# Interleaving the x-tile norms with the first projection steps, and loading the residual x tiles early

## The chip, the cores and the metric

The kernel runs on all 8 cores of one Trainium2 chip. Each core takes one half (2048 tokens) of one of the four sequences; the cores don't exchange data. The metric is the device time in microseconds (us) of the slowest core. Lower is better.

## What is computed

One decoder layer. The first part is a norm, one wide projection whose columns feed a gated convolution (`a`) and a gated chunk mixer (`bo`), and an output projection with a residual; the second is a cross-attention into a short memory, again with a residual, and a final norm.

```
h = rms_norm(x, norm_mix_g)
gb, gc, xa, za, u, v, zb = split(h @ w_in)          # 7 x 1024 columns
a  = gb * causal_dwconv3(gc * xa) * silu(za)
bo = gelu(u) * chunk_gating(layernorm(gelu(v))) * silu(zb)
x  = x + concat(a, bo) @ w_out
q  = rms_norm(x, norm_x_g) @ w_q;  k, vv = rms_norm(mem) @ w_kv
x  = x + (softmax(q k^T / 16) vv) @ w_xo
out = rms_norm(x, norm_final_g)
```

## The kernel before

A small program object (`Prog`) keeps one list of operations per engine, in the order in which the Python code emits them, and turns reads and writes of named keys into semaphore waits. Nothing reorders them later: **each engine runs its own list from top to bottom**, and an instruction that waits holds up all that stands behind it on that engine.

**Front stage.** The 16 x tiles (128 tokens each) are normed and transposed into `hT` by `norm_T_tile` (L320). One tile is a chain over five engines: SP loads x; ScalarE takes the square and its sum (L329, "the square"); GpSimd makes the reciprocal root (L331, L334); VectorE scales (L341, "the scaling"); TensorE makes 8 transposes (L345, called T here, T0 to T15 by tile, and one before them for the two halo tokens); ScalarE copies them from PSUM to `hT` (L356, "the copy"). The copy is put off by one tile (`pend`, `flush`).
Four tiles are one token group `tg`. Once the four tiles of a group are there, the first column block (j = 0) is computed for it, 32 matmuls of 512 columns at L391 in four runs of eight: gc and xa (`step_gcxa`, L457), za (`step_za`, L476) and gb (`step_gb`, L481). After gc, ScalarE copies the result (L460); after xa, VectorE multiplies (L468); after za, ScalarE takes the SiLU (L478); after gb, VectorE runs the three taps (L486, L490) and two products (L494, L496). The loop is at L589 to L604. For group 0 two short halo matmul runs (L400) are added. The two memory tiles follow (L607).

**Middle stage.** The 50 or so other column blocks of `w_in`, with `hT` complete.

**Second stage.** `s1_pe(tt)` (L650) is the output projection of one tile of 128 tokens, 32 matmuls at L655. The first two, `EARLY_S1 = 2`, stand among the last steps of the middle stage. Then comes `P.barrier` (L667): every engine but TensorE waits for the last operation that each engine has been given before that point. Behind it GpSimd loads `w_xo` in two halves (L687). Both halves name the keys of `hT` as written, so the second load waits until the first has landed. SP loads the final gain and the residual x tiles (L711). Then a pipeline of generators (`tile_gen`, L700; the loop L803 to L812) takes tile after tile through: residual add (L713), square (L718), root on GpSimd (L692, L695), scaling (L721), 8 transposes (L726), q (L736), scores (L748), values (L758, L763), division (L766, L769), 8 transposes (L776), `w_xo` (L785), final norm. `s1_pe(2)` stands between L763 and L776 of tile 0.

## Time and profile before

| | |
|---|---|
| median of 2 runs | 878.93 us (878.41 to 879.46) |
| profiled execution, its own time | 879.92 us |
| its span, slowest core (core 6) | 878.3 us (the eight cores: 867.7 to 878.3) |
| TensorE matmul busy | 738.4 us, 84% of the span |
| VectorE, ScalarE, GpSimd busy | 39%, 31%, 18% |
| chain that ended last | TensorE 74%, VectorE 9%, DMA 6% |

All rows are of core 6, whose span ends last. The page gives for each engine the busy time; the timeline gives start, duration and, in brackets, how long the engine had stood idle before and on whom it waited. The granted clock of TensorE is given as a share of 2.4 GHz: 1.00 is 2.4 GHz and 0.50 is 1.2 GHz. Matmul ends are modelled, so a run of matmuls is best measured from its start to the start of what follows.

### The profile page before, as it was taken

How to read it: one execution, taken by the hardware profiler on the slowest of the kernel's cores; microseconds unless marked ns; L12 is line 12 of the kernel's file. 1: busy time of each engine (PE TensorE's matmuls, PEld its weight loads, DVE VectorE, ACT ScalarE, POOL GpSimd, SP SyncE). 2: the span in 40 equal slices, each digit the busy share in tenths (PEclk: the TensorE clock that was granted, in tenths of full speed). 3: DMA queues.
4: the chain of work that ended last, by engine and by line, in shares of the span. 5: the costliest groups of instructions: out<-in, count | busy, mean ns of one | idle time of the engine just before them, and what ended most of it. 6: DMA issues, size and time to landing. Idle time of an engine off the chain costs nothing.

```text
span 878.3 us, 14637 instructions; the slowest of 8 cores (867.7 to 878.3 us)
## 1 busy us (share of the span) xinstructions
PE 738.4 (84%) x5000; PEld 400.6 (46%) x5000; DVE 343.9 (39%) x742; ACT 270.7 (31%) x511; POOL 160.1 (18%) x307
## 2 busy tenths in 40 slices
PE   0655678999899999899999999089899999989984
PEld 0322233544444444344545454065555565555562
DVE  1334325034643554200566664233343333344322
ACT  2444401212111111233666664032322232222231
POOL 2411121011111111111555543100000000010000
PEclk9966679899999999999999999589999999999997
DMA  9996055033575553663225210611112111112101
GB/s 214 203 208 145 1 49 49 1 36 33 76 93 72 78 48 36 84 85 37 26 25 50 25 14 1 162 32 49 49 58 69 68 49 50 49 49 96 49 26 48
DMA packets 75624, 56.86 MB, mean 65 GB/s; under 512 B 60320, under 2 KB 64416, under 8 KB 75552
## 3 DMA queue, kind: packets, MB, share of 16 engines
q0 software_dynamic: 67056, 27.60, 27.1%
q1 hardware_dynamic: 8496, 28.34, 9.8%
q8 instruction: 41, 0.67, 0.3%
q14 instruction: 31, 0.25, 0.1%
HBM read 75.13 MB, written 8.39 MB: 95 GB/s over the span
## 4 chain that ended last, share of the span: by engine, by line
PE 74%; DVE 9%; DMA 6%; issue 5%; ACT 4%; POOL 1%; SPq 1%; DVEq 0%; ACTq 0%; POOLq 0%
PE ps L391 40%; PE ps L655 13%; PE ps L736 7%; PE ps L785 7%; DMA sb_regB<-w_in 3%; DVE sb_regB L490 2%; PE ps L758 2%; ACT sb_regB L752 2%; DVE sb_regB L494 2%; DMA sb_regA<-w_xo 2%; DMA sb_mixT<-x 1%; DVE sb_regB L789 1%; ACT sb_regB L329 1%; PE ps L527 1%; PE ps L444 1%
## 5 line engine op out<-in xcount | busy, mean ns | idle before, releaser
L391 PE MATMUL ps<-sb_regA,sb_regB 128*128 128x512 bf16 x1792 | 408.1, 386 | 22.5 <-DVE sb_regB L494 11.1
L391 PEld LDWEIGHTS ps<-sb_regA,sb_regB 128*128 128x128 bf16 x1792 | 173.0, 98 | 234.5 <-issue 40.8
L655 PE MATMUL ps<-sb_wout,sb_mixT 128*128 128x512 bf16 x512 | 114.8, 383 | 0.0
L381 POOL DMA_DIRECT2D sb_regB<-w_in x56 | 51.0, 913 | 259.5 <-PE ps L391 252.2
L655 PEld LDWEIGHTS ps<-sb_wout,sb_mixT 128*128 128x128 bf16 x512 | 49.3, 98 | 57.9 <-issue 2.3
L468 DVE TENSOR_TENSOR sb_regB<-ps,sb_regB 128x512 bf16<-128x512 f32 x32 | 22.1, 690 | 118.7 <-PE ps L391 118.7
L736 PE MATMUL ps<-sb_regB 128*128 128x128 bf16 x1024 | 63.0, 225 | 1.5 <-DVE sb_regB L729 1.5
L718 ACT ACTIVATE sb_regB<-sb_regB 128x1024 bf16<-128x1024 f32 x16 | 16.9, 1057 | 152.1 <-DVE sb_regB L713 152.1
L460 ACT ACTIVATE sb_regB<-ps 128x512 bf16<-128x512 f32 x32 | 19.1, 597 | 143.5 <-PE ps L391 143.5
L438 ACT ACTIVATE sb_regB<-psT,sb_regB 128x128 bf16<-128x128 bf16 x128 | 48.1, 456 | 48.1 <-POOL sb_regB L433 48.1
L736 PEld LDWEIGHTS ps<-sb_regB 128*128 128x128 bf16 x1024 | 61.1, 101 | 1.7 <-issue 1.7
L345 PE MATMUL psT<-sb_ident,sb_regB 128*128 128x128 bf16 x152 | 17.5, 286 | 52.0 <-DVE sb_regB L341 49.1
L785 PE MATMUL ps<-sb_regA,sb_regB 128*128 128x512 bf16 x256 | 59.6, 387 | 1.3 <-ACT sb_regB L779 1.3
L692 POOL TENSOR_SCALAR sb_regB<-sb_regB 128x1 f32<-128x1 f32 x32 | 6.1, 190 | 278.1 <-ACT sb_regB L718 158.0
L510 DVE TENSOR_TENSOR sb_mixT<-sb_mixT,sb_regB 128x512 bf16<-128x512 bf16 x32 | 13.6, 425 | 98.6 <-ACT sb_regB L508 98.6
L490 DVE SCALAR_TENSOR_TENSOR sb_regB<-sb_regB,sb_convw 128x512 bf16<-128x512 bf16 x64 | 48.1, 751 | 7.0 <-DVE sb_regB L490 0.5
L713 DVE TENSOR_TENSOR sb_regB<-ps,sb_regB 128x512 f32<-128x512 f32 x32 | 21.9, 690 | 58.9 <-DMA sb_regB<-x 37.4
L789 DVE TENSOR_TENSOR sb_regB<-ps,sb_regB 128x512 f32<-128x512 f32 x32 | 22.1, 691 | 56.2 <-PE ps L785 56.2
L758 PE MATMUL ps<-sb_Vt,sb_regB 128*128 128x256 bf16 x128 | 21.5, 270 | 25.4 <-ACT sb_regB L752 25.4
L494 DVE TENSOR_TENSOR sb_regB<-ps,sb_regB 128x512 bf16<-128x512 f32 x32 | 22.1, 692 | 47.7 <-PE ps L391 45.5
L345 PEld LDWEIGHTS psT<-sb_ident,sb_regB 128*128 128x128 bf16 x152 | 13.3, 128 | 56.9 <-issue 56.9
L785 PEld LDWEIGHTS ps<-sb_regA,sb_regB 128*128 128x128 bf16 x256 | 24.8, 100 | 29.3 <-issue 3.9
(80 smaller groups left out, 703.5 us busy)
## 6 DMA issues: line engine op xcount, KB each, us to landing
sb_regB<-w_in POOLq DMA_DIRECT2D x56, 256.0 KB, 4.9
sb_mixT<-x SPq DMA_DIRECT2D x16, 512.0 KB, 9.7
sb_regB<-x SPq DMA_DIRECT2D x16, 512.0 KB, 4.3
out<-sb_regB SPq DMA_DIRECT2D x16, 512.0 KB, 2.9
sb_wout<-w_kv POOLq DMA_DIRECT2D x4, 1024.0 KB, 35.4
sb_wout<-w_out POOLq DMA_DIRECT2D x4, 1024.0 KB, 9.1
sb_regB<-w_q POOLq DMA_DIRECT2D x2, 1024.0 KB, 9.6
sb_regA<-w_xo POOLq DMA_DIRECT2D x2, 1024.0 KB, 10.9
```

The lines of the kernel that those rows point to most:

```text
L345: P.pe(lambda e, kc=kc: e.transpose(out=psT[tb][:, kc * 128:(kc + 1) * 128], in_=hn[:, h3, kc * 128:(kc + 1) * 128], identity=ident[:]), r ...
L381: lambda e, slot=slot, col=col: e.dma_start(out=wblk[:, slot, :, :], in_=w_in_v[:, :, col:col + 128]),
L391: P.pe(lambda e, k=k, b=b: e.matmul(out=psf[b][:, :], lhsT=wblk[:, slot, k, :], rhs=hT[:, k, 2 + tg * 512:2 + (tg + 1) * 512], start=(k == ...
L438: P.act(lambda e, ck=ck: e.activation(out=Abf[:, par, ck, :], in_=psT[tb][:, ck * 128:(ck + 1) * 128], func=AF.Identity, scale=rs4[:, par, ...
L468: P.dve(lambda e: e.tensor_tensor(out=ybuf[:, jy, 2 + tg * 512:2 + (tg + 1) * 512], in0=psf[b2][:, :], in1=gcs[:, p2, :], op=ALU.mult), re ...
L490: P.dve(lambda e, kk=kk: e.scalar_tensor_tensor(out=ccv[:, p2, :], in0=ybuf[:, jy, tg * 512 + kk:tg * 512 + kk + 512], scalar=convw[:, j * ...
L494: P.dve(lambda e: e.tensor_tensor(out=gbc[:, p2, :], in0=psf[b][:, :], in1=ccv[:, p2, :], op=ALU.mult), reads=[("ps", b), ("ccv", p2)], wr ...
L655: P.pe(lambda e, cg=cg, jc=jc: e.matmul(out=psf[B[cg]][:, :], lhsT=mixT[:, jc, r0:r0 + 128], rhs=wout[:, jc, cg * 512:(cg + 1) * 512], sta ...
L736: P.pe(lambda e, c=c, k=k, bq=bq: e.matmul(out=psf[bq][:, (c % 4) * 128:(c % 4 + 1) * 128], lhsT=wq[:, k, c * 128:(c + 1) * 128], rhs=Tb[: ...
L758: P.pe(lambda e, h=h, mt=mt: e.matmul(out=psf[B[h // 2]][:, (h % 2) * 256:(h % 2 + 1) * 256], lhsT=Eb[:, sl, mt, h, :], rhs=Vt[:, mt, h * ...
L785: P.pe(lambda e, cg=cg, k=k: e.matmul(out=psf[B[cg]][:, :], lhsT=Tb[:, sl, k, :], rhs=wxo[:, k, cg * 512:(cg + 1) * 512], start=(k == 0), ...
L789: P.dve(lambda e, cg=cg: e.tensor_tensor(out=x1[:, xl, cg * 512:(cg + 1) * 512], in0=psf[B[cg]][:, :], in1=x1[:, xl, cg * 512:(cg + 1) * 5 ...
```

## The change

It has three parts.

1. In the front stage a helper `xtile(tt)` emits one tile's norm. Tiles 0 to 3 are emitted as before. Then for each group the four tiles of the next group are emitted one by one between the steps of this group: a tile, gc and xa, a tile, za, a tile, gb, a tile.
2. The load of the first four residual x tiles (`x1_load`) is emitted ahead of the barrier. Their buffers now lie where the norm's scratch and two constants lay (`LATE_KEYS`), so each load waits only for the last users of those. `REGB` grows by 1152 elements to make room.
3. `EARLY_S1` becomes 3: `s1_pe(2)` is emitted ahead of the barrier, behind the end of the middle stage.

```diff
-REGB = 33024
+REGB = 34176
...
+        X1_OFF = ar.off
+        hn = ar.alloc([3, 1024], BF16)
+        sqj = ar.alloc([2, 1024], BF16)
+        gmixb = ar.alloc([1024], F32)
+        wsb = ar.alloc([8, 128], BF16)
+        trilb = ar.alloc([128], BF16)
+        LATE_END = ar.off
+        LATE_KEYS = [("hn", i) for i in range(3)] + [("sqj", q) for q in range(2)] + ["gmixb", "wsb", "trilb"]
...
+        NX1 = 4
+        ar.off = X1_OFF
+        x1 = ar.alloc([NX1, 1024], F32)
...
+        def xtile(tt):
+            pend.append(norm_T_tile(x_d[tt * 128:(tt + 1) * 128, :], None, "gmixb", hT, 2 + tt * 128, 0, 128,
+                                    [("hT", tt // 4)], gfull=gmixb))
+            flush(1)
+            if tt == 1:
+                load_block_upto(5)
+
+        for tt in range(4):
+            xtile(tt)
+        flush(0)
         for tg in range(4):
-            for tt in range(4 * tg, 4 * tg + 4):
-                pend.append(norm_T_tile(x_d[tt * 128:(tt + 1) * 128, :], None, "gmixb", hT, 2 + tt * 128, 0, 128,
-                                        [("hT", tg)], gfull=gmixb))
-                flush(1)
-                if tt == 1:
-                    load_block_upto(5)
+            steps = [lambda tg=tg: step_gcxa(bi, bi + 1, 0, tg), lambda tg=tg: step_za(bi + 2, 0, tg),
+                     lambda tg=tg: step_gb(bi + 3, 0, tg), None]
+            for k in range(4):
+                if tg < 3:
+                    xtile(4 * (tg + 1) + k)
+                if steps[k] is not None:
+                    steps[k]()
             flush(0)
-            step_gcxa(bi, bi + 1, 0, tg)
-            step_za(bi + 2, 0, tg)
-            step_gb(bi + 3, 0, tg)
...
+        def x1_load(tt):
+            xl = tt % NX1
+            r0 = tt * 128
+            extra = LATE_KEYS if tt < NX1 else []
+            P.dma("sp", "x1s%d" % xl, lambda e: e.dma_start(out=x1[:, xl, :], in_=x_d[r0:r0 + 128, :]),
+                  writes=[("x1", xl, 0), ("x1", xl, 1)] + extra)
+
-        EARLY_S1 = 2
-        for t_ in range(EARLY_S1):
+        EARLY_S1 = 3
+        for t_ in range(NX1):
+            x1_load(t_)
+        for t_ in range(2):
             s1_pe(t_)
             advance()
         while active:
             advance()
+        s1_pe(2)
 
         P.barrier(exempt=("pe",))
...
-            P.dma("sp", "x1s%d" % xl, lambda e: e.dma_start(out=x1[:, xl, :], in_=x_d[r0:r0 + 128, :]), writes=X1K)
+            if tt >= NX1:
+                x1_load(tt)
```

TensorE, front stage, before: the `psT<-sb_ident` rows are the transposes (8 per tile), the 512-column rows the runs gc, xa, za, gb, the 2-column rows the halo.

```order
L345 MATMUL psT<-sb_ident,sb_regB 128x128 x40
L391 MATMUL ps<-sb_regA,sb_regB 128x512 x8
L400 MATMUL ps<-sb_regA,sb_regB 128x2 x8
L391 MATMUL ps<-sb_regA,sb_regB 128x512 x8
L400 MATMUL ps<-sb_regA,sb_regB 128x2 x8
L391 MATMUL ps<-sb_regA,sb_regB 128x512 x16
L345 MATMUL psT<-sb_ident,sb_regB 128x128 x32
L391 MATMUL ps<-sb_regA,sb_regB 128x512 x32
```

The same place in the changed kernel, whose line numbers are a few higher (L351 transposes, L397 matmul runs, L406 halo).

```order
L351 MATMUL psT<-sb_ident,sb_regB 128x128 x48
L397 MATMUL ps<-sb_regA,sb_regB 128x512 x8
L406 MATMUL ps<-sb_regA,sb_regB 128x2 x8
L397 MATMUL ps<-sb_regA,sb_regB 128x512 x8
L406 MATMUL ps<-sb_regA,sb_regB 128x2 x8
L351 MATMUL psT<-sb_ident,sb_regB 128x128 x8
L397 MATMUL ps<-sb_regA,sb_regB 128x512 x8
L351 MATMUL psT<-sb_ident,sb_regB 128x128 x8
L397 MATMUL ps<-sb_regA,sb_regB 128x512 x8
L351 MATMUL psT<-sb_ident,sb_regB 128x128 x16
L397 MATMUL ps<-sb_regA,sb_regB 128x512 x16
```

Four tiles in one block of 32 transposes have become one tile before gc, one behind xa, one behind za, one behind gb.

ScalarE, the same place, before: from the last two copies of group 0 (L356) to the copies of group 1; L460 is behind gc, L464 behind its halo, L478 the SiLU behind za, L329 the square.

```order
L356 ACTIVATE sb_regA<-psT 128x8x128 x2
L460 ACTIVATE sb_regB<-ps 128x512
L464 ACTIVATE sb_regB<-ps 128x2
L478 ACTIVATE sb_mixT<-ps 128x512
L329 ACTIVATE sb_regB<-sb_mixT 128x1024 x2
L356 ACTIVATE sb_regA<-psT 128x8x128
L329 ACTIVATE sb_regB<-sb_mixT 128x1024
L356 ACTIVATE sb_regA<-psT 128x8x128
L329 ACTIVATE sb_regB<-sb_mixT 128x1024
L356 ACTIVATE sb_regA<-psT 128x8x128 x2
```

And in the changed kernel (L335 square, L362 copy, L466 behind gc, L470 halo, L484 SiLU).

```order
L362 ACTIVATE sb_regA<-psT 128x8x128 x2
L335 ACTIVATE sb_regB<-sb_mixT 128x1024
L466 ACTIVATE sb_regB<-ps 128x512
L470 ACTIVATE sb_regB<-ps 128x2
L335 ACTIVATE sb_regB<-sb_mixT 128x1024
L362 ACTIVATE sb_regA<-psT 128x8x128
L484 ACTIVATE sb_mixT<-ps 128x512
L335 ACTIVATE sb_regB<-sb_mixT 128x1024
L362 ACTIVATE sb_regA<-psT 128x8x128
L335 ACTIVATE sb_regB<-sb_mixT 128x1024
L362 ACTIVATE sb_regA<-psT 128x8x128 x2
L335 ACTIVATE sb_regB<-sb_mixT 128x1024
```

The second tile's square now stands behind the copy of gc, and the third tile's square behind the SiLU of za.

TensorE at the start of the second stage, before: L655 is `s1_pe(1)`, the last L444 is the end of the middle stage, and from L726 on it is tile 0.

```order
L655 MATMUL ps<-sb_wout,sb_mixT 128x512 x32
L444 MATMUL ps<-sb_regB 128x128 x8
L726 MATMUL ps<-sb_ident,sb_regB 128x128 x8
L736 MATMUL ps<-sb_regB 128x128 x64
```

And in the changed kernel (L669 output projection, L450, L749, L759 for L655, L444, L726, L736).

```order
L669 MATMUL ps<-sb_wout,sb_mixT 128x512 x32
L450 MATMUL ps<-sb_regB 128x128 x8
L669 MATMUL ps<-sb_wout,sb_mixT 128x512 x32
L749 MATMUL ps<-sb_ident,sb_regB 128x128 x8
L759 MATMUL ps<-sb_regB 128x128 x64
```

The third output projection has moved from between L763 and L776 of tile 0 to in front of tile 0's first transposes. On VectorE the scalings follow the same interleaving, the second tile's behind the product of xa and the fourth tile's behind the two products of gb. On GpSimd the four `w_kv` loads have moved from behind tile 3's root to behind tile 7's.

## Rows read from the trace of the kernel before

**Rows 1.** Windows: busy us (count) of PE, PEld, DVE, ACT, POOL; clock, DMA, GB/s.

```profile
54.70:77.30 22.60, 13.74 (x64) 6.70 (x64) 8.71 (x10) 9.32 (x14) 4.06 (x8) 0.65 1.09 210
124.00:534.00 410.00, 392.30 (x2094) 186.98 (x2092) 179.83 (x511) 136.01 (x286) 97.92 (x169) 0.99 0.41 47
549.60:569.40 19.80, 0.04 (x1) 0.07 (x2) 4.17 (x7) 1.15 (x2) 2.35 (x4) 0.55 0.68 166
```

**Rows 2.** Timeline of TensorE, front stage: start us, duration us, what, [idle before].

```profile
29.89 1.01 PE L345 MATMUL psT<-sb_ident,sb_regB 128*128 128x128 bf16 x8 [1.16 <-DVE sb_regB L341]
32.22 3.57 PE L391 MATMUL ps<-sb_regA,sb_regB 128*128 128x512 bf16 x8 [1.32 <-ACT sb_regA L356]
35.85 2.03 PE L391 MATMUL ps<-sb_regA,sb_regB 128*128 128x512 bf16 x8
...
54.69 9.70 PE L391 MATMUL ps<-sb_regA,sb_regB 128*128 128x512 bf16 x32 [1.32 <-ACT sb_regA L356]
67.13 1.01 PE L345 MATMUL psT<-sb_ident,sb_regB 128*128 128x128 bf16 x8 [2.74 <-DVE sb_regB L341]
...
72.88 1.01 PE L345 MATMUL psT<-sb_ident,sb_regB 128*128 128x128 bf16 x8 [2.94 <-DVE sb_regB L341]
75.01 1.01 PE L345 MATMUL psT<-sb_ident,sb_regB 128*128 128x128 bf16 x8 [1.12 <-DVE sb_regB L341]
77.34 8.63 PE L391 MATMUL ps<-sb_regA,sb_regB 128*128 128x512 bf16 x32 [1.32 <-ACT sb_regA L356]
88.71 0.61 PE L345 MATMUL psT<-sb_ident,sb_regB 128*128 128x128 bf16 x8 [2.74 <-DVE sb_regB L341]
...
98.52 9.98 PE L391 MATMUL ps<-sb_regA,sb_regB 128*128 128x512 bf16 x32 [1.32 <-ACT sb_regA L356]
```

**Rows 3.** Timeline of ScalarE in the group that begins at 54.69.

```profile
62.76 0.60 ACT L478 ACTIVATE sb_mixT<-ps 128x512 bf16<-128x512 f32 x1 [3.81 <-PE ps L391]
63.25 1.05 ACT L329 ACTIVATE sb_regB<-sb_mixT 128x1024 bf16<-128x1024 f32 x1
...
69.16 1.05 ACT L329 ACTIVATE sb_regB<-sb_mixT 128x1024 bf16<-128x1024 f32 x1
```

**Rows 4.** Timeline of VectorE in the same group.

```profile
61.04 0.69 DVE L468 TENSOR_TENSOR sb_regB<-ps,sb_regB 128x512 bf16<-128x512 f32 x1 [8.84 <-PE ps L391]
...
64.57 0.69 DVE L494 TENSOR_TENSOR sb_regB<-ps,sb_regB 128x512 bf16<-128x512 f32 x1 [0.66 <-PE ps L391]
...
65.70 1.28 DVE L341 SCALAR_TENSOR_TENSOR sb_regB<-sb_mixT,sb_regB 128x1024 bf16<-128x1024 f32 x1
...
71.45 1.28 DVE L341 SCALAR_TENSOR_TENSOR sb_regB<-sb_mixT,sb_regB 128x1024 bf16<-128x1024 f32 x1 [2.67 <-POOL sb_regB L334]
```

**Rows 5.** The chain that ended last, start of the second stage: start, duration, what.

```profile
551.98 0.51 issue
552.49 13.61 DMA sb_regA<-w_xo
566.14 0.47 issue
566.63 0.74 POOL sb_regA L687
```

**Rows 6.** Timeline of TensorE and VectorE at the start of the second stage.

```profile
549.46 0.75 DVE L447 SCALAR_TENSOR_TENSOR sb_regB<-ps,sb_lng,sb_regB 128x512 bf16<-128x512 f32 x1 [4.64 <-PE ps L444]
...
569.36 1.01 PE L726 MATMUL ps<-sb_ident,sb_regB 128*128 128x128 bf16 x8 [19.79 <-DVE sb_regB L721]
...
582.09 7.07 PE L655 MATMUL ps<-sb_wout,sb_mixT 128*128 128x512 bf16 x32
...
582.66 1.29 DVE L769 TENSOR_TENSOR sb_regB<-ps,sb_regB 128x512 bf16<-128x512 f32 x2
...
588.99 0.61 PE L776 MATMUL ps<-sb_ident,sb_regB 128*128 128x128 bf16 x8
```

**Rows 7.** The page's list of DMA issues: count, size, median us to landing.

```profile
sb_wout<-w_out POOLq DMA_DIRECT2D x4, 1024.0 KB, 9.1
```

More of the change, by code:

```diff
@@ L286, in build_program @@
         tm4 = ar.alloc([2, 4], F32)
-        hn = ar.alloc([3, 1024], BF16)
-        sqj = ar.alloc([2, 1024], BF16)
         ss = ar.alloc([NXS], F32)
@@ L293, in build_program @@
         WcT = ar.alloc([8, 128], BF16)
-        wsb = ar.alloc([8, 128], BF16)
-        trilb = ar.alloc([128], BF16)
-        gmixb = ar.alloc([1024], F32)
-        p1_end = ar.off
+        NX1 = 4
+        ar.off = X1_OFF
+        x1 = ar.alloc([NX1, 1024], F32)
+        assert ar.off <= LATE_END, (ar.off, LATE_END)
         cnt = {"c": 0}
@@ L665, in build_program @@
             advance()
+        s1_pe(2)
         P.barrier(exempt=("pe",))
-        ar.off = WQ_EL
+        ar.off = LATE_END
         gfin = ar.alloc([1024], F32)
-        NX1 = 4
-        x1 = ar.alloc([NX1, 1024], F32)
         tokb = ar.alloc([NS2, 1024], BF16)
```

## The prediction

> **What bounds the kernel now.** I read the windows by stage first, then the timelines of the two stages that the change touches. In the middle stage TensorE is busy 392 of 410 us at a clock of 0.99 [rows 1]: the change doesn't reach it, and nothing is to be had there. In the window of one token group of the front stage TensorE is busy 13.7 of 22.6 us at a mean clock of 0.65, and no other engine is busy for even half of it [rows 1]. So that stage is bound by a chain, not by an engine: square, root, scaling, T, copy, tile after tile. At the start of the second stage TensorE is idle for 19.8 us [rows 1, 6], and the chain that ended last goes there through the first `w_xo` load, 13.61 us [rows 5].
>
> **The front stage before.** From 54.69 to 77.34 one group takes 22.65 us: 9.70 us of matmul runs, 4.04 us for four T of 1.01, and the rest, 8.9 us, idle [rows 2]. The next takes 21.2 us, with 8.63 of matmuls. The matmul runs begin at half clock (3.57 us for the first eight of group 0) and end at full clock (the next eight took 2.03) [rows 2].
>
> **What interleaving does to the chain.** The idea is that a tile's norm runs while TensorE multiplies. But each tile's operations are emitted behind the previous step, and each engine takes its list in order. I go through a group and ask for each T what it must wait for.
> - *First T to gc*: nothing. The runs gc and xa follow T at once, since the copies of this group are done.
> - *xa to the second T*: its scaling is queued on VectorE behind the product of xa. That product begins about 0.2 us after the run (64.57 against 54.69 + 9.70 = 64.39 for gb [rows 2, 4]), takes 0.69 and 0.1 to the next start; from scaling to T is 1.43 (65.70 to 67.13 [rows 2, 4]). Idle: 2.4 us.
> - *za to the third T*: its square is queued on ScalarE behind the SiLU of za. SiLU 0.2 after the run; square 0.49 later (62.76 to 63.25 [rows 3]); scaling 2.29 later (69.16 to 71.45 [rows 3, 4]); T 1.43 later. Idle: 4.4 us.
> - *gb to the fourth T*: its scaling is queued behind the two products of gb, as the next group's first scaling was before. Idle: 2.74 us, as measured [rows 2].
> - *fourth T to the first T of the group after*: copy, square, root and scaling in a row, TensorE has nothing between. Before, two such T were 5.75 us apart (67.13 to 72.88 [rows 2]). Idle: 4.74 us.
>
> The sum is 14.3 us idle in each group, against 8.9 before. The four waits were met once a group while two squares ran back to back; now each is met by itself, with a short run between.
>
> **The matmul runs.** Every run now begins after such a wait. Eight matmuls take 3.4 us at half and 1.73 at full clock (32 in 6.90 us from 582.09 to 588.99 [rows 6]). Before, 32 took 9.70, 8.63 and 9.98 [rows 2], 2.5 us above the 6.9 on average, so the clock rose some 5 us after the first began (at half clock two us do the work of one). Now a T runs right ahead of gc, so I set the rise 4 to 5 us behind the start of gc. After a wait of 2.74 us the clock had fallen once (T 1.01 us at 67.13) and held once (0.61 at 88.71) [rows 2]; after the longer ones it was always low. So: gc 3.4, xa 2.3 (the rise falls within it), za 2.6 (between both levels), gb 3.4: 11.7 us in a group. Bounds: 8.63, the least of before, and 13.7, all at half clock.
>
> **Sum of the front stage.** T4 now stands ahead of gc of group 0: it begins at 29.89 + 5.75 = 35.64 and gc at 36.65 instead of 32.22 [rows 2]. A group is 4.04 + 14.3 + 11.7 = 30.0 us; group 0 has 0.5 more for the halo. T8 is at 66.1, T12 at 96.1, T15 at 96.1 + 30.0 - 5.75 = 120.4, and gc of group 3 follows 2.33 later (75.01 to 77.34 [rows 2]): 122.7 us. Before it began at 98.52 [rows 2]. **The front stage loses 24.2 us.** Group 3 itself and the memory tiles are as before. The `w_kv` loads start some 25 us later; they are read before the fifth entry of the block order, behind the front stage, so I set them at nothing. The x tiles are loaded six ahead, also nothing. Bounds: three groups with matmuls 3.1 us shorter or 2.0 longer, -9.2 and +6.0, so 15 to 30 us lost.
>
> **The start of the second stage.** Before, TensorE waited for tile 0's scaling, that for the root on GpSimd, and this stood behind the second `w_xo` load, which waits until the first has landed [rows 5]. The change leaves that order. So the residual tile's arrival was not what ended the wait, and loading it early takes nothing away by itself. What changes:
> - The barrier now also covers the third output projection. It starts when VectorE has freed its bank, 549.46 + 0.75 [rows 6], say 550.3, and takes 6.9: 557.2 instead of 552.0. The first `w_xo` load goes out 0.5 later: 557.7.
> - That load shared the DMA engines with three x tiles and the gain and took 13.61 us [rows 5]. Now only the gain is beside it. Loads of this size took 9.1 us [rows 7]; I take 9.5: landed at 567.2. Bounds 9.1 and 13.6.
> - From landing to T was 569.36 - 566.14 = 3.2 us [rows 5, 6]: tile 0's T at 570.4, 1.0 later than before.
> - The output projection no longer stands at 582.09, 12.7 behind that T. It hid the division, which ends at 582.66 + 1.29 and lets the second transposes begin 0.14 later, at 584.1 instead of 588.99 [rows 6]. That gives 4.9.
>
> So this part gains 4.9 - 1.0 = 3.9 us; bounds 4.3 gained and 0.2 lost. After that the pipeline is the same.
>
> **Total.** 24.2 - 3.9 = +20.3 us. The profiled execution took 879.92, 1.0 above the median of the runs, 878.93; carried to the median: 899.2 us.
>
> **The rivals.**
> *The interleaving hides the chain* (faster). The place is ScalarE: if the squares and copies ran in the shadow of the runs, TensorE would lose none of the 8.9 us of idle time in three groups: -26.7 + 4.4 - 3.9, so 853 us. It decides from the point where the four waits of a group sum to less than 8.9. For it: no engine but TensorE is half busy [rows 1]. Against it: the square of the third tile stands behind the SiLU of za, so no square is ready early. 4%.
> The Trainium skill, Perfetto Trace Analysis, section Optimization Strategy, says that a kernel whose regimes have different busiest engines may gain from interleaving these. By that rule this rival would hold. The trace shows no busiest engine in the one regime, only waits, so I don't follow it here.
> *The clock holds* (not slower). Waits are shorter singly than the group's chain of before, and the clock once held across 2.74 us [rows 2]. If it held throughout, a group would have 6.9 us of runs and T of 0.61: 23.6 us; gc of group 3 at 103.5, 5 us late; its own runs 3 us shorter: with the 3.9, 877 us. Against it: waits of 4.4 and 4.74 stand in each group, and the T behind such gaps took 1.01 [rows 2]. 8%.
> *GpSimd isn't held up.* If the `w_xo` load were not in the way of the root, tile 0's T would come some 8 us earlier, at the end of add, square, root and scaling after 557: 891 us. Against it: the root's place behind L687 [rows 5]. 5%.
>
> **How the numbers follow.** My case has 83%, with its own range of 890 to 909 us from the bounds above. It is slower by over 2% (about what a measurement of this kernel can tell from no change) above 896.5, which I give 0.72 of the case: 0.60. Slower within 2% is the rest, 0.23, and with the second and third rivals 0.36. Faster by over 2% is the first rival, 0.04. The range is 887 to 909.
>
> **What would show it.** In the changed kernel's front stage T should come in fours spread over a group of about 30 us, with waits near 2.4, 4.4, 2.7 and 4.7 us, and gc of group 3 near 123 us. ScalarE's squares should begin about 0.5 us behind the SiLU. At the second stage TensorE should idle some 13 us after the third output projection, GpSimd still waiting for the first `w_xo` load, and the second transposes of tile 0 should come about 4 us earlier against the end of the middle stage. I'm wrong if the waits inside a group sum to less than 10 us, or if the runs stay at full clock.

## The result, and the profile after

The changed kernel takes 896.7 us (median of 9 runs, 893.51 to 898.75), the kernel before 879.11 us beside it (median of 8, 878.29 to 880.49). The ratio is 1.0194, 95% interval 1.0178 to 1.021: 17.6 us slower. In some executions of any of these kernels the cores of one die run at a lower granted clock and the time is longer; all medians here leave such runs out. The profiled execution took 893.51 us, with a span of 892.0 us on core 2, the slowest; the eight cores span 883.4 to 892.0. All rows of the kernel after are of core 2 and carry its line numbers: L345 is now L351, L391 is L397, L444 is L450, L655 is L669, L687 is L709, L726 is L749, L736 is L759, L776 is L799.

First the windows, with the columns of [rows 1]: one token group of the front stage, the start of the second stage. The middle stage is as before (TensorE busy 393.62 of 419.00 us from 130 to 549, clock 0.98).

```profile
64.21:91.80 27.59, 13.10 (x64) 6.35 (x66) 8.63 (x10) 9.21 (x14) 4.27 (x10) 0.69 1.11 204
567.00:589.00 22.00, 7.99 (x39) 3.83 (x40) 3.68 (x7) 1.15 (x2) 2.35 (x4) 0.77 0.45 84
```

A group holds the same matmuls as in [rows 1] (64, busy 13.10 us, before 13.74), but takes 27.59 us instead of 22.6. The work didn't grow; the waits did. The timeline of TensorE in the front stage shows where, with the columns of [rows 2]:

```profile
44.17 0.61 PE L351 MATMUL psT<-sb_ident,sb_regB 128*128 128x128 bf16 x8 [2.27 <-DVE sb_regB L347]
...
64.21 1.01 PE L351 MATMUL psT<-sb_ident,sb_regB 128*128 128x128 bf16 x8 [4.80 <-DVE sb_regB L347]
65.02 4.57 PE L397 MATMUL ps<-sb_regA,sb_regB 128*128 128x512 bf16 x16
72.18 0.61 PE L351 MATMUL psT<-sb_ident,sb_regB 128*128 128x128 bf16 x8 [2.58 <-DVE sb_regB L347]
72.62 1.89 PE L397 MATMUL ps<-sb_regA,sb_regB 128*128 128x512 bf16 x7
78.82 1.01 PE L351 MATMUL psT<-sb_ident,sb_regB 128*128 128x128 bf16 x8 [4.31 <-DVE sb_regB L347]
79.62 3.62 PE L397 MATMUL ps<-sb_regA,sb_regB 128*128 128x512 bf16 x8
85.98 1.01 PE L351 MATMUL psT<-sb_ident,sb_regB 128*128 128x128 bf16 x8 [2.74 <-DVE sb_regB L347]
91.80 1.01 PE L351 MATMUL psT<-sb_ident,sb_regB 128*128 128x128 bf16 x8 [4.80 <-DVE sb_regB L347]
...
100.87 0.85 PE L351 MATMUL psT<-sb_ident,sb_regB 128*128 128x128 bf16 x8 [2.14 <-DVE sb_regB L347]
...
116.35 1.01 PE L351 MATMUL psT<-sb_ident,sb_regB 128*128 128x128 bf16 x8 [2.74 <-DVE sb_regB L347]
118.68 2.72 PE L397 MATMUL ps<-sb_regA,sb_regB 128*128 128x512 bf16 x6 [1.32 <-ACT sb_regA L362]
```

One group has four waits for the scaling, 2.58, 4.31, 2.74 and 4.80: 14.4 us. Between T8 at 64.21 and T12 at 91.80, gc and xa, za and gb stand apart, each with a T ahead of it. gc of group 3 starts at 118.68 instead of 98.52.

Why each wait has its length is on ScalarE and VectorE [rows 3, 4]. First ScalarE, then VectorE, in the same group:

```profile
74.61 0.60 ACT L484 ACTIVATE sb_mixT<-ps 128x512 bf16<-128x512 f32 x1 [4.10 <-PE ps L397]
75.10 1.05 ACT L335 ACTIVATE sb_regB<-sb_mixT 128x1024 bf16<-128x1024 f32 x1
```

```profile
69.70 0.69 DVE L474 TENSOR_TENSOR sb_regB<-ps,sb_regB 128x512 bf16<-128x512 f32 x1 [5.63 <-PE ps L397]
70.75 1.28 DVE L347 SCALAR_TENSOR_TENSOR sb_regB<-sb_mixT,sb_regB 128x1024 bf16<-128x1024 f32 x1 [0.35 <-POOL sb_regB L340]
77.39 1.29 DVE L347 SCALAR_TENSOR_TENSOR sb_regB<-sb_mixT,sb_regB 128x1024 bf16<-128x1024 f32 x1 [5.36 <-POOL sb_regB L340]
```

ScalarE stands idle for 4.10 us, waiting for za's matmuls, with the square (L335) of the third tile queued behind the SiLU (L484). The square itself needs nothing of za. It starts 0.49 us behind the SiLU, its scaling follows at 77.39, T at 78.82. The second tile's scaling (70.75) stands in the same way behind the product of xa (L474, done at 70.39); in this group it then waits another 0.35 us for its root on GpSimd.

At the start of the second stage the chain that ended last still goes through the first `w_xo` load [rows 5]. The row of the chain, then GpSimd's timeline at the second load:

```profile
574.90 9.85 DMA sb_regA<-w_xo
```

```profile
585.30 0.74 POOL L709 DMA_DIRECT2D sb_regA<-w_xo  x1 [9.54 <-DMA sb_regA<-w_xo]
```

The load takes 9.85 us instead of 13.61, and GpSimd stands idle for 9.54 of them. TensorE there, beside [rows 6]:

```profile
565.88 0.61 PE L450 MATMUL ps<-sb_regB 128*128 128x128 bf16 x8
567.27 7.07 PE L669 MATMUL ps<-sb_wout,sb_mixT 128*128 128x512 bf16 x31 [0.78 <-DVE sb_regB L453]
588.02 1.01 PE L749 MATMUL ps<-sb_ident,sb_regB 128*128 128x128 bf16 x8 [13.69 <-DVE sb_regB L744]
590.51 6.34 PE L759 MATMUL ps<-sb_regB 128*128 128x128 bf16 x64 [1.48 <-DVE sb_regB L752]
...
603.05 1.18 PE L799 MATMUL ps<-sb_ident,sb_regB 128*128 128x128 bf16 x8 [1.27 <-DVE sb_regB L792]
604.03 4.80 PE L759 MATMUL ps<-sb_regB 128*128 128x128 bf16 x64
```

The third output projection (567.27) now stands ahead of the wait, which is 13.69 us instead of 19.79. Counted from the start of the last matmuls of the middle stage (565.88, before 548.97), tile 0's T comes 22.14 us later (before 20.39) and its second transposes 37.17 us later (before 40.02).

For the comparison of kernels I read three marks on each of the eight cores and took the mean: the start of T15, the start of the last matmuls of the middle stage, and the end of the span. Both kernels were profiled a second time, in the last two runs below.

| mean of eight cores, us | T15 | end of middle stage | from there to the end | span |
|---|---|---|---|---|
| before, two executions | 95.7, 95.9 | 543.6, 543.7 | 329.0, 328.4 | 872.6, 872.1 |
| after, two executions | 115.3, 115.3 | 561.8, 561.7 | 325.4, 326.8 | 887.2, 888.4 |
| interleaving alone | 115.5 | 562.4 | 326.0 | 888.4 |
| second-stage parts alone | 95.1 | 542.4 | 328.1 | 870.5 |
| early x loads alone | 95.5 | 542.9 | 324.8 | 867.8 |
| `EARLY_S1 = 3` alone | 95.4 | 542.7 | 327.3 | 870.0 |
| after, second `w_xo` load free | 115.8 | 562.2 | 317.3 | 879.5 |
| the same, barrier ahead of the projection | 115.9 | 562.2 | 309.3 | 871.5 |
| after, squares one tile ahead | 82.1 | 527.6 | 325.0 | 852.6 |
| after, norms two tiles ahead | 66.8 | 515.5 | 326.7 | 842.1 |
| norms two ahead, grouped order | 81.1 | 526.5 | 326.2 | 852.7 |
| all three mends | 68.4 | 516.7 | 309.7 | 826.4 |

### The profile page after: what moved, and what is told of

It reads as the page before. It is cut to its first block, busy times and chain, and to the rows that moved or that the text cites. A ratio compares the mean times of both kernels' runs of the same rounds, so it can differ in the third digit from the quotient of the medians.

```text
span 892.0 us, 14570 instructions; the slowest of 8 cores (883.4 to 892.0 us)
## 1 busy us (share of the span) xinstructions
PE 735.9 (83%) x4922; PEld 403.0 (45%) x5000; DVE 343.6 (39%) x742; ACT 270.3 (30%) x511; POOL 157.9 (18%) x307
## 4 chain that ended last, share of the span: by engine, by line
PE 73%; DVE 10%; issue 6%; ACT 4%; DMA 3%; POOL 1%; SPq 1%; DVEq 0%; ACTq 0%; POOLq 0%
PE ps L397 40%; PE ps L669 12%; PE ps L759 7%; PE ps L808 6%; DVE sb_regB L496 2%; DVE sb_regB L347 2%; DVE sb_regB L500 2%; PE ps L781 2%; ACT sb_regB L775 2%; PE psT L351 1%; ACT sb_regB L335 1%; DVE sb_regB L812 1%; DMA sb_mixT<-x 1%; DMA sb_regA<-w_xo 1%; PE ps L799 1%
## 5 line engine op out<-in xcount | busy, mean ns | idle before, releaser
L397 PE MATMUL ps<-sb_regA,sb_regB 128*128 128x512 bf16 x1747 | 408.0, 388 | 21.3 <-DVE sb_regB L500 11.6
L397 PEld LDWEIGHTS ps<-sb_regA,sb_regB 128*128 128x128 bf16 x1792 | 174.0, 99 | 228.9 <-issue 37.2
L669 PE MATMUL ps<-sb_wout,sb_mixT 128*128 128x512 bf16 x496 | 110.1, 379 | 1.9 <-DVE sb_regB L453 0.8
L351 PE MATMUL psT<-sb_ident,sb_regB 128*128 128x128 bf16 x152 | 17.4, 285 | 71.4 <-DVE sb_regB L347 68.5
L669 PEld LDWEIGHTS ps<-sb_wout,sb_mixT 128*128 128x128 bf16 x512 | 48.9, 98 | 57.6 <-issue 0.9
L759 PE MATMUL ps<-sb_regB 128*128 128x128 bf16 x1024 | 65.0, 228 | 1.5 <-DVE sb_regB L752 1.5
L466 ACT ACTIVATE sb_regB<-ps 128x512 bf16<-128x512 f32 x32 | 19.1, 597 | 151.1 <-PE ps L397 151.1
L474 DVE TENSOR_TENSOR sb_regB<-ps,sb_regB 128x512 bf16<-128x512 f32 x32 | 22.1, 690 | 110.2 <-PE ps L397 110.2
L759 PEld LDWEIGHTS ps<-sb_regB 128*128 128x128 bf16 x1024 | 63.2, 103 | 1.7 <-issue 1.7
L444 ACT ACTIVATE sb_regB<-psT,sb_regB 128x128 bf16<-128x128 bf16 x128 | 48.1, 456 | 48.2 <-POOL sb_regB L439 48.2
L741 ACT ACTIVATE sb_regB<-sb_regB 128x1024 bf16<-128x1024 f32 x16 | 16.9, 1057 | 147.0 <-DVE sb_regB L736 147.0
L714 POOL TENSOR_SCALAR sb_regB<-sb_regB 128x1 f32<-128x1 f32 x32 | 6.1, 190 | 273.1 <-ACT sb_regB L741 152.1
L516 DVE TENSOR_TENSOR sb_mixT<-sb_mixT,sb_regB 128x512 bf16<-128x512 bf16 x32 | 13.6, 425 | 98.6 <-ACT sb_regB L514 98.6
L351 PEld LDWEIGHTS psT<-sb_ident,sb_regB 128*128 128x128 bf16 x152 | 13.3, 127 | 78.8 <-issue 78.8
L347 DVE SCALAR_TENSOR_TENSOR sb_regB<-sb_mixT,sb_regB 128x1024 bf16<-128x1024 f32 x17 | 21.8, 1283 | 54.9 <-POOL sb_regB L340 54.7
L736 DVE TENSOR_TENSOR sb_regB<-ps,sb_regB 128x512 f32<-128x512 f32 x32 | 21.8, 690 | 51.2 <-DMA sb_regB<-x 28.7
## 6 DMA issues: line engine op xcount, KB each, us to landing
sb_wout<-w_out POOLq DMA_DIRECT2D x4, 1024.0 KB, 11.5
```

What stands on the lines that cost most here:

```text
L347: P.dve(lambda e: e.scalar_tensor_tensor(out=hn[:, h3, :], in0=xs, scalar=rs[:, s:s + 1], in1=gfull, op0=ALU.mult, op1=ALU.mult), reads=xs ...
L351: P.pe(lambda e, kc=kc: e.transpose(out=psT[tb][:, kc * 128:(kc + 1) * 128], in_=hn[:, h3, kc * 128:(kc + 1) * 128], identity=ident[:]), r ...
L397: P.pe(lambda e, k=k, b=b: e.matmul(out=psf[b][:, :], lhsT=wblk[:, slot, k, :], rhs=hT[:, k, 2 + tg * 512:2 + (tg + 1) * 512], start=(k == ...
L444: P.act(lambda e, ck=ck: e.activation(out=Abf[:, par, ck, :], in_=psT[tb][:, ck * 128:(ck + 1) * 128], func=AF.Identity, scale=rs4[:, par, ...
L669: P.pe(lambda e, cg=cg, jc=jc: e.matmul(out=psf[B[cg]][:, :], lhsT=mixT[:, jc, r0:r0 + 128], rhs=wout[:, jc, cg * 512:(cg + 1) * 512], sta ...
L759: P.pe(lambda e, c=c, k=k, bq=bq: e.matmul(out=psf[bq][:, (c % 4) * 128:(c % 4 + 1) * 128], lhsT=wq[:, k, c * 128:(c + 1) * 128], rhs=Tb[: ...
```

## The experiments

The theory: the interleaving puts work that a tile could do early behind work that it doesn't need, so the front stage loses, and the second stage gains a little. The rivals: the second stage is what loses; the clock or the DMA queues, not the order, make the front slower; GpSimd's wait for `w_xo` doesn't matter. Diffs are against the kernel after, where nothing else is said. Every experiment computes the whole layer.

**The parts one by one.** The interleaving alone:

```diff
-        EARLY_S1 = 3
-        for t_ in range(NX1):
-            x1_load(t_)
+        EARLY_S1 = 2
...
-        s1_pe(2)
...
-            if tt >= NX1:
-                x1_load(tt)
+            x1_load(tt)
```

> Only the interleaving of the x-tile norms (part 1); the residual loads stand behind the barrier and the third output projection between L763 and L776 of tile 0, as before. Theory (each T meets its own wait, 14.4 us a group against 8.9): the whole loss of the front stage stays and the small gain of the second stage is gone, so 898 to 901 us, gc of group 3 near 119 us. Rival (the loss comes from the early loads or the barrier, the interleaving itself is neutral): 879 us.

Measured: 895.78 us, ratio 1.019 [1.0177, 1.0204], 16.7 us slower. It is under the forecast by 2 us and carries nearly the whole loss. Its second stage isn't quite that of before: the residual tiles still go to the new buffers, which matters behind the middle stage (last section of the experiments).

Parts 2 and 3 together, with the front loop as before:

```diff
-            for k in range(4):
-                if tg < 3:
-                    xtile(4 * (tg + 1) + k)
-                if steps[k] is not None:
-                    steps[k]()
+            for tt in range(4 * tg, 4 * tg + 4):
...
+            step_gcxa(bi, bi + 1, 0, tg)
+            step_za(bi + 2, 0, tg)
+            step_gb(bi + 3, 0, tg)
```

> Only parts 2 and 3; the front stage is emitted as before. Theory: tile 0's first transposes some 2 us later against the end of the middle stage, its second transposes 3 us earlier: 876 us. Rival (the residual tile's arrival ended the wait at the second stage): the wait of 19.8 us loses the 6 us until the residual add, and the third output projection hides another 7: 866 to 870 us.

Measured: 877.74 us, ratio 0.9973 [0.9956, 0.999]: 1 to 4 us gained. As expected, tile 0's T comes some 2 us later against the end of the middle stage and its second transposes some 3 us earlier (means of the cores 22.7 and 37.1, before 20.6 and 40.5). Then each part by itself, from that kernel. First the early loads without the third projection:

```diff
-        EARLY_S1 = 3
+        EARLY_S1 = 2
...
-        s1_pe(2)
```

> Only the early loads (part 2); EARLY_S1 is 2 and the front stage as before. Theory (GpSimd waits for the first w_xo load, which shared the DMA engines with three x tiles): this load takes 9.5 to 10 us instead of 13.6, so 3.8 us gained: 875 us. Rival (the residual tile's arrival ended the wait): 6.3 us gained: 873 us; a third one (the loads don't disturb each other): 879 us.

Measured: 874.92 us, ratio 0.9959 [0.9946, 0.9972]. T of tile 0 comes 16.7 us after the end of the middle stage (mean of the cores, before 20.6 and 20.4 in two executions): GpSimd waits 8.1 to 10.5 us for the first `w_xo` load, where it waited 12.2 to 15.9 in the kernel before. Then the third projection without the early loads, from the same kernel:

```diff
-        for t_ in range(NX1):
-            x1_load(t_)
...
-            if tt >= NX1:
-                x1_load(tt)
+            x1_load(tt)
```

> Only EARLY_S1 = 3 (part 3), the residual tiles loaded behind the barrier, the front stage as before. Theory: the barrier comes 5.3 us later and with it the w_xo load, still 13.6 us long; tile 0's first transposes 5.3 us later, its second ones 0 to 1 us later or earlier: 879 to 880 us. Rival (the moved matmuls fill the wait): 4 to 7 us gained, 872 to 875 us.

Measured: 878.97 us, ratio 0.9997 [0.9984, 1.001]. Tile 0's T came 3.0 us later than before (mean of the cores 23.6), not the 5.3 expected. Part 3 gains nothing, and with part 2 it is no help either: the two together leave 328.1 us from the end of the middle stage on, the loads alone 324.8. Against the loads alone, the barrier behind the third projection puts tile 0's T 5.9 us later; with the projection out of the way its second transposes are only 0.4 later (37.1, 36.7); but the tile behind them then takes 21.1 us instead of 18.7 (means of the cores).

**GpSimd's wait.** The second `w_xo` load no longer names the keys of `hT`, so it doesn't wait for the first:

```diff
-                  writes=HT_KEYS + [("wxo", g)])
+                  writes=(HT_KEYS if g == 0 else []) + [("wxo", g)])
```

> The changed kernel, but the second w_xo load doesn't name the keys of hT, so it doesn't wait for the first to land. Theory (the root of tile 0 stands behind that wait on GpSimd): tile 0's first transposes come 5.5 us after the barrier instead of 13.7, 8 us gained against the changed kernel: 888 to 889 us. Rival (something else holds tile 0 up): 896 to 897 us.

Measured: 889.81 us, ratio 1.0125 [1.0108, 1.0142], 6.9 us under the kernel after, a little less than expected. GpSimd's timeline (core 1) has both loads issued together now, with the root's first step (L714) 0.65 us behind them; the idle time of 9.54 us ahead of the second load is gone:

```profile
576.13 1.60 POOL L709 DMA_DIRECT2D sb_regA<-w_xo  x2 [10.85 <-PE ps L669]
578.37 0.19 POOL L714 TENSOR_SCALAR sb_regB<-sb_regB 128x1 f32<-128x1 f32 x1 [0.65 <-ACT sb_regB L741]
```

T of tile 0 comes 13.2 us after the end of the middle stage on every core, where the kernel after spread over 21.0 to 22.6. Next, from that kernel, the barrier is emitted ahead of the third projection as well:

```diff
-        s1_pe(2)
-
         P.barrier(exempt=("pe",))
+        s1_pe(2)
```

> As the kernel in which the second w_xo load doesn't wait, and the barrier is emitted ahead of the third output projection, so that the residual add of tile 0 needn't wait for its end. Theory: tile 0's chain runs beside the third output projection, its first transposes come at that projection's end or 1 us behind it; 13 us gained against the changed kernel: 883 us. Rival (the barrier costs nothing): as without this edit, 888 us.

Measured: 879.36 us, ratio 1.0009 [0.9999, 1.002], some 4 us better than expected. TensorE (core 2) now runs the third projection beside add, square, root and scaling:

```profile
569.02 7.07 PE L669 MATMUL ps<-sb_wout,sb_mixT 128*128 128x512 bf16 x32 [0.78 <-DVE sb_regB L453]
575.92 0.61 PE L749 MATMUL ps<-sb_ident,sb_regB 128*128 128x128 bf16 x8
578.01 3.73 PE L759 MATMUL ps<-sb_regB 128*128 128x128 bf16 x64 [1.48 <-DVE sb_regB L752]
...
587.95 1.19 PE L799 MATMUL ps<-sb_ident,sb_regB 128*128 128x128 bf16 x8 [1.27 <-DVE sb_regB L792]
```

There is no wait ahead of T any more, and the 64 matmuls of q take 3.73 us instead of 6.34: the clock doesn't fall there either. The wait of 1.27 us ahead of the second transposes stays, and behind it the next 64 take 6.08 us. From the end of the middle stage on, 309.3 us are left of 325.4.

**Looking ahead in the front stage.** `norm_T_tile` is cut into three functions that can be emitted apart: load, square and root at once; `scale()`; `transp()`. First, the square and root of the next tile are emitted one tile early:

```diff
+        AH_SQ = 1
+        AH_SC = 0
...
-            pend.append(norm_T_tile(x_d[tt * 128:(tt + 1) * 128, :], None, "gmixb", hT, 2 + tt * 128, 0, 128,
-                                    [("hT", tt // 4)], gfull=gmixb))
+            for t in range(-1, tt + AH_SQ + 1):
+                start(t)
+            scale_upto(tt + AH_SC)
+            tiles[tt][1]()
+            pend.append(tiles[tt][2])
```

> The changed kernel, but each tile's load, square and root are emitted one tile earlier; scaling, transposes, copy and steps stay in place. Theory: the waits behind za (4.3) and between a group's last T and the next group's first (4.8) go to under 1 us, those behind xa (2.3) and gb (2.7) stay: about 6 us a group instead of 14.4, gc of group 3 at 90 to 95 us, 868 to 873 us in all. Rival (the loss is the clock: runs that each begin at half speed): the waits change but the runs stay slow, and the time stays above 879 us.

Measured: 862.71 us, ratio 0.9797 [0.9766, 0.9828], 5 us below the forecast. So the waits, not a clock that stays low whatever the order, carry the loss. In the timeline of TensorE (core 3) the T behind za waits for nothing; others still wait for the scaling:

```profile
62.18 3.40 PE L399 MATMUL ps<-sb_regA,sb_regB 128*128 128x512 bf16 x8
65.42 0.61 PE L353 MATMUL psT<-sb_ident,sb_regB 128*128 128x128 bf16 x8
...
70.49 0.61 PE L353 MATMUL psT<-sb_ident,sb_regB 128*128 128x128 bf16 x8 [2.74 <-DVE sb_regB L348]
```

Then, from that kernel, square, root and scaling, all two tiles early:

```diff
-        AH_SQ = 1
-        AH_SC = 0
+        AH_SQ = 2
+        AH_SC = 2
```

> The changed kernel, but each tile's load, square, root and scaling are emitted two tiles earlier; transposes, copy and steps stay in place. Theory: no T waits for its scaling any more, a group takes 11 to 14 us, gc of group 3 at 65 to 75 us, 848 to 856 us in all. Rival (another bound stands behind the chain: the arrival of the x tiles beside the w_kv loads, or VectorE): gc of group 3 at 85 us or later, T waits on x tiles, 865 us or more.

Measured: 847.07 us, ratio 0.9635 [0.9621, 0.9649]: 32 us under the kernel before and 50 under the kernel after, with the same operations, and a little below the forecast. One group of TensorE's timeline (core 3):

```profile
45.60 5.23 PE L399 MATMUL ps<-sb_regA,sb_regB 128*128 128x512 bf16 x16 [0.49 <-ACT sb_regA L364]
50.67 0.61 PE L353 MATMUL psT<-sb_ident,sb_regB 128*128 128x128 bf16 x8
51.12 1.89 PE L399 MATMUL ps<-sb_regA,sb_regB 128*128 128x512 bf16 x8
52.84 0.61 PE L353 MATMUL psT<-sb_ident,sb_regB 128*128 128x128 bf16 x8
53.29 1.89 PE L399 MATMUL ps<-sb_regA,sb_regB 128*128 128x512 bf16 x8
55.80 0.61 PE L353 MATMUL psT<-sb_ident,sb_regB 128*128 128x128 bf16 x8 [0.62 <-ACT sb_regA L364]
57.75 0.61 PE L353 MATMUL psT<-sb_ident,sb_regB 128*128 128x128 bf16 x8 [1.34 <-ACT sb_regA L364]
58.86 5.30 PE L399 MATMUL ps<-sb_regA,sb_regB 128*128 128x512 bf16 x16 [0.51 <-ACT sb_regA L364]
```

A group takes 13.26 us (45.60 to 58.86). No T waits for a scaling; the short waits left are for ScalarE's copies. With so little idle time the T take 0.61 us and za and gb run at 1.89: part of the gain is the clock, and it comes with the order. On this core gc and xa still begin slowly, 5.07 us at a granted clock of 0.67, where they take 3.45 at 1.00 in the last kernel below (48.53 to 51.98).

Does the looking ahead need the interleaving? The last kernel, in the grouped order of before:

```diff
-            for k in range(4):
-                if tg < 3:
-                    xtile(4 * (tg + 1) + k)
-                if steps[k] is not None:
-                    steps[k]()
+            for tt in range(4 * tg, 4 * tg + 4):
+                xtile(tt)
...
+            step_gcxa(bi, bi + 1, 0, tg)
+            step_za(bi + 2, 0, tg)
+            step_gb(bi + 3, 0, tg)
```

> The norms emitted two tiles ahead, as in the run that gave 847.1, but the transposes of a group's four tiles back to back ahead of its steps, as in the kernel before; all else as in the kernel after. It tells whether the looking ahead pays by itself or only together with the interleaving. Theory, both are needed: two of four tiles per group are ready when their transposes come, the other two wait for the chain over ScalarE, GpSimd and VectorE, some 2.5 us each with nothing beside them: 3 groups x 5 us more than 847.1, so 857 to 866 us, the sum of TensorE's waits for VectorE's scaling in the front stage at 10 to 20 us (2.9 in the interleaved run). Rival A, looking ahead does it all and the order of the steps doesn't matter: 845 to 851. Rival B, looking ahead pays nothing in grouped order: 876 or more, near the kernel before.

Measured: 862.24 us, ratio 0.9805 [0.9769, 0.984], within the forecast. TensorE (core 2):

```profile
52.80 9.62 PE L399 MATMUL ps<-sb_regA,sb_regB 128*128 128x512 bf16 x32 [2.23 <-ACT sb_regA L364]
62.26 1.06 PE L353 MATMUL psT<-sb_ident,sb_regB 128*128 128x128 bf16 x16
65.28 0.61 PE L353 MATMUL psT<-sb_ident,sb_regB 128*128 128x128 bf16 x8 [1.96 <-DVE sb_regB L348]
67.08 0.61 PE L353 MATMUL psT<-sb_ident,sb_regB 128*128 128x128 bf16 x8 [1.20 <-DVE sb_regB L348]
69.54 9.79 PE L399 MATMUL ps<-sb_regA,sb_regB 128*128 128x512 bf16 x32 [1.84 <-ACT sb_regA L364]
```

Two T run at once, the other two wait, and the group takes 16.74 us instead of 13.26. The waits for the scaling were forecast too large: they sum to 5.7 to 7.9 us in the front stage, not 10 to 20. In the group shown 3.16 us are such waits and 1.84 is one for ScalarE's copies. So about half of the 32 us is the looking ahead (16.9, 879.1 to 862.2, with the 1 to 4 us of the second-stage parts, which are in both kernels) and the other half the interleaving on top of it (15.1, 862.2 to 847.1). The same interleaving without it costs 16.7.

**All three mends together.** Norms two ahead, the second load free, the barrier ahead of the projection (the diffs above):

> The kernel after with all three mends: norms emitted two tiles ahead of their transposes (as in the run that gave 847.1), the second w_xo load free of the first, and the barrier emitted ahead of the third output projection (the two that together took 16.4 us off the kernel after). Theory, the two places are apart in time and don't touch each other, so the gains add: 847.1 - 16.4 = 830.7, so 828 to 834 us; the first transposes of the second stage start 8 us after the end of the middle stage, the second ones 20 us after it. Rival, the front stage now runs ahead of something that the second stage also needs (w_in blocks, GpSimd's list, the clock) and part of the second gain is lost: 836 to 845, with the two distances above 10 and 23 us.

Measured: 830.7 us (829.24 to 831.85), ratio 0.9444 [0.9423, 0.9465], as the theory has it: 48 us under the kernel before. On core 7, the slowest, the window of a group shows the clock at 1.00 (so does the next group's), and the timeline of TensorE what comes later:

```profile
47.90:61.50 13.60, 10.50 (x71) 5.49 (x72) 10.12 (x13) 10.62 (x17) 8.42 (x15) 1.00 0.95 175
```

```profile
89.97 3.57 PE L399 MATMUL ps<-sb_regA,sb_regB 128*128 128x512 bf16 x8 [6.98 <-DMA sb_regB<-w_in]
```

TensorE waits 6.98 us here for a block of `w_in`. The wait isn't new, but it has grown: in the mean of the cores it is 4.5 us here, 2.6 and 2.1 in the two executions of the kernel before. The faster front stage is now nearer to being limited by its loads. That wasn't worked on.

**Both kernels once more.** Does the difference behind the middle stage belong to the kernels? The kernel before:

> The kernel before once more, unchanged, for a second profile. In the first one the time from the end of the middle stage to the end was 329.0 us in the mean of the eight cores; in the kernel with the interleaving alone it was 326.0, in the kernel after 325.4. If the 3 us belong to the kernels, this run shows 328 to 330 again; if they are what two executions differ by (the w_xo loads of the cores falling apart or together), it shows 325 to 328.

Measured: 879.34 us, and 328.4 us behind the middle stage. The kernel after:

> The kernel after once more, unchanged. If the second-stage parts are worth the 3.9 us forecast, the time from the end of the middle stage to the end is again 325 to 326 us in the mean of the eight cores, and the time 894 to 898; if they are worth 1 us or less, it lies at most 1 us below that of the kernel before in this same call. T15, the last transposes of the front stage, at 115 us in the mean either way.

Measured: 895.76 us, and 326.8. So the kernel after is some 2.6 us shorter there (means of two, 328.7 and 326.1). The interleaving alone has 326.0 too, but its residual loads are not those of before: in the new buffers each of them names all of `LATE_KEYS` as written, so each waits until the one before has landed. SP's three loads on core 6, in the kernel before and with the interleaving alone:

```profile
552.78 2.04 SPq L711 DMA_DIRECT2D sb_regB<-x  x3
569.54 12.63 SPq L678 DMA_DIRECT2D sb_regB<-x  x3
```

They go out within 2.04 us in the one and spread over 12.63 in the other, and the first `w_xo` load beside them is shorter: GpSimd waits for it 13.5 and 13.3 us in the two executions of before (means of the cores), 11.5 with the interleaving alone, 11.0 with `EARLY_S1 = 3` alone, which has the same spread, and 9.3 to 10.1 with the early loads. What the second-stage parts add to an interleaved kernel with the old loads was not run.

## Why the prediction was right, and where its sizes were off

The forecast was 899.2 us, slower; measured were 896.7, slower, inside the range. By its steps:

- **The waits: right.** Forecast 2.4, 4.4, 2.74 and 4.74 in a group, 14.3 in all; measured 2.58, 4.31, 2.74 and 4.80, 14.4, in the group at 64.21. Each was read from a row of before by asking what stands ahead of the operation in its engine's list.
- **The matmul runs: a little too large in the sum, and not the same in each group.** Forecast 11.7; in the group at 64.21 they take 4.58 + 1.89 + 3.62 = 10.1 (each from its start to the start of the next wait), in the one before it 10.6 without the halo, in the one behind it 6.12 + 3.37 + 3.62 = 13.1. In the first two the clock held across the first wait: behind 2.27 and 2.58 us T took 0.61, and za 1.89 where I had set 2.6. In the third it fell across a shorter one, 2.14 us (T 0.85, za 3.37).
- **The T: too large by 1.0 us a group.** I charged 4 x 1.01 us. A run starts 0.81, 0.44 and 0.80 us behind the start of its T (65.02 - 64.21, 72.62 - 72.18, 79.62 - 78.82); only the last T of a group, with a wait behind it, counts in full: 3.06. In [rows 2] every T shown was followed by a wait, and so counted in full.
- **The front stage:** with these two terms mis-sized T15 came at 116.35 instead of 120.4, gc of group 3 at 118.68 instead of 122.7. Of the 4.1 us the T make 2.7 and the runs 1.2. Lost were 20.2 us on the profiled cores (118.68 - 98.52) and 19.5 in the mean, not 24.2. The middle stage gave back 1.4 of them (446.5 us from T15 to its end, before 447.9, by the table), which I had set at nothing. Part of that is a shorter wait for the `w_in` block behind the memory tiles (means of the cores 2.6 and 2.1 us in the two executions before, 1.2 and 1.5 after).
- **The second stage: the parts of the step were right, its sum wrong.** T of tile 0 came 1.75 us later against the end of the middle stage (forecast 1.0), the first `w_xo` load took 9.85 us (forecast 9.5), the second transposes came 2.85 us earlier (forecast 3.9). What failed is "After that the pipeline is the same". The moved projection had covered the division; without it TensorE waits 1.27 us ahead of the second transposes, and goes on at half clock. These are windows of the kernel after, from the second transposes of tile 0 and from those of tile 1, then one of the kernel before:

```profile
603.05:623.30 20.25, 18.56 (x158) 12.40 (x161) 8.28 (x12) 5.37 (x9) 1.48 (x4) 0.92 0.07 28
623.30:642.00 18.70, 17.02 (x160) 11.06 (x161) 7.32 (x10) 5.26 (x9) 1.48 (x4) 1.00 0.17 57
```

```profile
644.90:665.50 20.60, 18.77 (x162) 11.48 (x160) 7.31 (x10) 5.26 (x9) 1.48 (x4) 0.92 0.16 53
```

  A tile takes 18.7 us at full clock and 20.25 here: 1.6 us of the 2.85 are given back at once. In the mean of the cores and both executions the second transposes come 3.5 us earlier and the tile behind them takes 1.7 longer; with the old front stage and the second-stage parts it takes 2.4 longer (21.6 us on core 0, 575.49 to 597.12). That is why those parts alone gain only 1 to 4 us. The mechanism was right, but the total came out so near by luck: the loss in the front was put 4.7 us too high (24.2 for 19.5), the gain in the second stage 1.3 too high (3.9 for 2.6), and the 1.4 of the middle stage were missing.
- **The rivals.** *The interleaving hides the chain* was wrong for this change, and its point of decision was right: the waits of a group would have to sum to less than 8.9 us. They sum to 14.4 here. In the run with norms two ahead they are gone, and the same interleaving gains. The rule that a kernel may gain from interleaving regimes (the Trainium skill, Perfetto Trace Analysis, section Optimization Strategy) held in that run and not in this change: 15.1 us gained on top of the grouped order with norms ahead, 16.7 lost without. *The clock holds*: it did across the first wait of most groups (2.24 to 2.59 us on the eight cores, T 0.61), not where that wait was 2.03 to 2.14 (T 0.78 to 0.97), and across 2.74 or more only once (core 1, at 84.19). *GpSimd isn't held up*: it was, for 9.54 us, until the load was freed.
- **Left open.** The interleaving alone is 2 to 3 us shorter behind the middle stage. Of this, 1.4 to 1.8 us stand ahead of the second transposes of tile 0 (38.7 us, before 40.5 and 40.1, means of the cores), where its loads are spread out. About 1 us more is the tile at 644.90 above: the kernel before loses 2.0 us there (20.6 instead of 18.7; on other cores 0.3 or 2.0), at a clock of 0.92 instead of 1.00. Such a tile stands in every kernel with the old front stage, in none with the interleaving, and not in the grouped order with norms ahead either. What makes it wasn't found. Also, the medians differ by 17.6 us where the profiled executions differ by 13.6 and 16.4 (893.51 - 879.92, 895.76 - 879.34).

## What to carry to other kernels

Where each engine runs its list in order, interleaving two streams in the code doesn't overlap them by itself: an operation of the one that is emitted behind one of the other waits for that one's inputs too. Emit what is ready early (here square, root and scaling) a tile or two ahead of where it is used, and then interleave; the two together were worth 32 us, the interleaving alone cost 17. And before moving a block of TensorE work out of a wait, ask what it covered there: an open wait of 1.27 us cost 1.5 to 2.9 us in the clock behind it on six of the eight cores, and 0.4 on the other two. Buffers that share one set of keys chain their loads, too: ask of every key which load it holds up.

## What the runs showed of the hardware that was not expected

- The granted clock fell while TensorE worked without a break. In the kernel before, 32 matmuls of an output projection (657.01 to 665.60) took 8.59 us, where they take 6.9 in [rows 6]. The windows of that stretch:

```profile
657.01:659.10 2.09, 2.09 (x9) 0.80 (x8) 1.99 (x4) 0.00 (x0) 0.00 (x0) 0.59 0.43 165
659.10:661.20 2.10, 2.10 (x7) 0.80 (x6) 0.88 (x2) 0.00 (x0) 0.00 (x0) 0.59 0.98 316
661.20:663.30 2.10, 2.10 (x12) 0.96 (x10) 0.68 (x1) 0.00 (x0) 0.00 (x0) 1.00 0.07 27
```

  The clock is 0.59 for 4.2 us and 1.00 behind it. From 644.97 to 657.00 it was 1.00. One wait of TensorE there is longer than in the tiles beside it, 1.61 us instead of 1.33, since ScalarE begins a square (L794) 0.28 us later behind its input:

```profile
655.56 0.27 PE L758 MATMUL ps<-sb_Vt,sb_regB 128*128 128x256 bf16 x1 [1.61 <-ACT sb_regB L752]
```

  All eight cores have this wait in this tile. On five the clock held behind it and the tile took 18.9 us, on three it fell and the tile took 20.6.
- In the kernel after, a wait of 1.27 us was followed by 0.98 us at a clock of 0.50 and 2.47 us at 0.55 (from 603.05). Ahead of it the clock was 0.99, with TensorE busy 2.83 of 6.10 us (596.90 to 603.00). In the front stage T ran at full speed behind waits of 2.24 to 2.59 us and slower behind shorter ones of 2.03 to 2.14. The length of the wait alone doesn't tell. What goes with it is the run ahead: on the eight cores T was slow wherever gc and xa had taken 6.01 to 6.43 us (6.12 ahead of 100.87), and at full speed wherever they had taken 4.52 to 5.76 (4.58 ahead of 72.18). Why was not looked into.
- The load of half of `w_xo`, 1 MB, took 13.61 us on core 6 with three x tiles beside it and 9.85 on core 2 of the kernel after without. GpSimd's waits for it over all cores go the same way: 12.1 to 15.9 us with the three issued together, 10.1 to 13.6 with the three one behind the other, 8.1 to 11.0 with none.
